# A decoder step on eight cores: the gated conv feed-forward with overlapped up-projection blocks, early residual loads and four PSUM bank pairs

### Which function is being tuned?

```python
def conv_ffn(h, past, w_up, w_conv, b_conv, w_down):
    up = h @ w_up                                   # 1024 -> 2 * 2816
    t = up.shape[1]
    full = jnp.concatenate([past.astype(up.dtype), up], axis=1)
    conv = b_conv + full[:, 0:t] * w_conv[0]
    for k in range(1, CONV_W):                      # CONV_W = 3
        conv = conv + full[:, k:k + t] * w_conv[k]
    gate, val = jnp.split(conv, 2, axis=-1)
    return (jax.nn.gelu(gate) * val) @ w_down, full[:, t:]

h2 = rms_norm(x, norm2_g) * (1 + scale_f) + shift_f
f, conv_new = conv_ffn(h2, conv_past, w_up, w_conv, b_conv, w_down)
x = x + gate_f * f
y = rms_norm(x, final_g)
```

### Which lines change?

The whole feed-forward phase is written anew. Up-projection blocks after the first begin two columns earlier and compute those two columns again, so that no values are carried; the decoding tokens are convolved from PSUM without a copy, with the past's part prepared once. The groups become blocks 0 and 1 with 7 token tiles, then 2, 3, 4 with 10 tiles. Weights have three slots and are loaded two columns ahead; the down-projection's are loaded in 11 pieces of two row blocks with names of their own, and `aT` has a name per column. All PSUM work rotates over four bank pairs. The residual is loaded a tile ahead, its addition and square are done in halves, and the conv state's transposes lie between the tiles. Removed lines are in the listing above, and here only the new ones are shown, without the unchanged parts of the down-projection.

```diff
+    UP = [(0, 512, 0, 0), (510, 512, 512, 2), (1020, 512, 1022, 2), (1530, 512, 1532, 2), (2040, 136, 2042, 2)]
+    GROUPS = [([0, 1], range(0, 7)), ([2, 3, 4], range(7, 17))]
...
+        NW = 3
...
+        def load_wdn(k0, k1):
+            P.dma("pool", wdn[:, k0:k1, :], cw(dr["wdn"][k0 * 128:k1 * 128, :]), writes=["wdn%d" % k for k in range(k0, k1)])
+        load_up(0)
+        load_up(1)
...
+        def banks():
+            p = rot[0] % 4
+            rot[0] += 1
+            return (2 * p, 2 * p + 1)
...
+            if ti < 4:
+                m = n - sk
+                for (c, ps, bkey, Ct, Ck, w0, w1, w2, bb) in info:
+                    P.op("act", lambda e, ps=ps, Ct=Ct, w2=w2, bb=bb: e.activation(Ct[:, 0:m], ps[:, sk:n], AF.Identity, bias=bb, scale=w2), reads=[bkey, "wc", "bcv"], writes=[Ck])
+                for (c, ps, bkey, Ct, Ck, w0, w1, w2, bb) in info:
+                    for d, w in ((1, w1), (2, w0)):
+                        a = 0 if sk else d
+                        P.op("dve", lambda e, ps=ps, Ct=Ct, w=w, a=a, d=d: e.scalar_tensor_tensor(Ct[:, a:m], ps[:, a + sk - d:n - d], w, Ct[:, a:m], ALU.mult, ALU.add),
+                             reads=[bkey, "wc", Ck], writes=[Ck])
...
+        def down_mm(t, bk, tail):
...
+            first = 22 - tail
+            for h in range(2):
+                for kc in range(first):
+                    mm(h, kc)
+            for h in range(2):
+                for kc in range(first, 22):
+                    mm(h, kc)
...
+        for gidx, (tiles, toks) in enumerate(GROUPS):
+            pend = []
+            for i in range(22):
+                r = (gidx * 22 + i) % NW
+                for n_, ti in enumerate(tiles):
+                    bk = banks()
+                    par = npar % 3
+                    npar += 1
+                    up_mm(i, ti, r, bk)
+                    up_conv(i, ti, bk, par)
+                    pend.append((i, ti, par))
+                    if len(pend) > 1:
+                        up_out(*pend.pop(0))
+                    if n_ == 0:
+                        if nload < 44:
+                            load_up(nload)
+                            nload += 1
+                        if gidx == 0 and 1 <= i < 12:
+                            load_wdn(2 * (i - 1), 2 * i)
+                        if i == 20:
+                            load_x1(toks[0])
+            while pend:
+                up_out(*pend.pop(0))
+            if gidx == 1:
+                for k in range(2):
+                    P.dma("sp", dr["pcv"][k].rearrange("(c p) -> p c", p=128), cvo[:, :, 0, k], reads=["cvo"])
+            prev = None
+            for t in toks:
+                bk = banks()
+                down_mm(t, bk, 2 if t == toks[0] else 0)
+                if prev is not None:
+                    down_out(*prev)
+                if t + 1 in toks:
+                    load_x1(t + 1)
+                prev = (t, bk)
+                if gidx == 1 and 8 <= t < 14:
+                    for c4 in range(2 * (t - 8), min(11, 2 * (t - 8) + 2)):
+                        b2 = banks()
...
+            down_out(*prev)
```

More of the change, by code:

```diff
@@ L1125, in ffn_phase, with col @@
+    GROUPS = [([0, 1], range(0, 7)), ([2, 3, 4], range(7, 17))]
+    def col(tok):
+        return tok - 896 if tok >= 896 else tok + 128
+    with contextlib.ExitStack() as ph:
+        NW = 3
         wug = [mk(ph, "wug%d" % i, [128, 8, 128], BF16) for i in range(NW)]
         wuv = [mk(ph, "wuv%d" % i, [128, 8, 128], BF16) for i in range(NW)]
-        def load_up(i, slot):
-            P.dma("pool", wug[slot][:], cw(dr["wup"][:, i * 128:(i + 1) * 128]), writes=["wug%d" % slot])
-            P.dma("pool", wuv[slot][:], cw(dr["wup"][:, DFF + i * 128:DFF + (i + 1) * 128]), writes=["wuv%d" % slot])
@@ L1131, in ffn_phase @@
[L1131 to L1142, removed]
@@ L1143, in ffn_phase @@
-        Ux = [mk(ph, "Ux%d" % i, [128, 16, 10]) for i in range(2)]
+        wdn = mk(ph, "wdn", [128, 22, D], BF16)
+        cvo = mk(ph, "cvo", [128, 44, 17, 2])
+        aT = mk(ph, "aT", [128, 22, 1280], BF16)
+        Cg = [mk(ph, "Cg%d" % i, [128, 512]) for i in range(3)]
+        Cv = [mk(ph, "Cv%d" % i, [128, 512]) for i in range(3)]
         x1t = [mk(ph, "x1t%d" % i, [128, D]) for i in range(2)]
         yt = [mk(ph, "yt%d" % i, [128, D]) for i in range(2)]
-        groups = [[0, 1], [2, 3, 4]]
@@ L1148, in ffn_phase, with load_up @@
[L1148 to L1162, removed]
+        def load_up(n):
+            i = n % 22
+            r = n % NW
+            P.dma("pool", wug[r][:], cw(dr["wup"][:, i * 128:(i + 1) * 128]), writes=["wug%d" % r])
+            P.dma("pool", wuv[r][:], cw(dr["wup"][:, DFF + i * 128:DFF + (i + 1) * 128]), writes=["wuv%d" % r])
@@ new lines, in load_wdn @@
+        def load_wdn(k0, k1):
+            P.dma("pool", wdn[:, k0:k1, :], cw(dr["wdn"][k0 * 128:k1 * 128, :]), writes=["wdn%d" % k for k in range(k0, k1)])
+        load_up(0)
+        load_up(1)
+        pv = pastT[:].rearrange("p c (n k) -> p c n k", k=2)
+        tpast = yt[0][:, 0:704].rearrange("p (c n) -> p c n", n=16)
+        w0b = wc[:, :, 0:1].to_broadcast([128, 44, 16])
+        w1b = wc[:, :, 1:2].to_broadcast([128, 44, 16])
+        P.op("dve", lambda e: e.tensor_tensor(tpast, pv[:, :, :, 1], w1b, ALU.mult), reads=["pastT", "wc"], writes=["yt0"])
@@ new lines, in ffn_phase @@
+        P.op("dve", lambda e: e.tensor_tensor(pv[:, :, :, 0], pv[:, :, :, 0], w0b, ALU.mult), reads=["pastT", "wc"], writes=["pastT"])
+        P.op("dve", lambda e: e.tensor_tensor(pv[:, :, :, 0], pv[:, :, :, 0], tpast, ALU.add), reads=["pastT", "yt0"], writes=["pastT"])
+        P.op("dve", lambda e: e.tensor_tensor(pv[:, :, :, 1], pv[:, :, :, 1], w0b, ALU.mult), reads=["pastT", "wc"], writes=["pastT"])
+        rot = [0]
+        def banks():
+            p = rot[0] % 4
+            rot[0] += 1
+            return (2 * p, 2 * p + 1)
@@ L1163, in up_s1, with up_mm @@
+        def up_mm(i, ti, r, bk):
+            c0, n, o0, sk = UP[ti]
+            for half, wsl in ((0, wug[r]), (1, wuv[r])):
+                wk = ("wug%d" if half == 0 else "wuv%d") % r
                 for k in range(8):
-                    P.op("pe", lambda e, k=k, bank=bank, wsl=wsl: e.matmul(pb[bank][:, 0:tn], wsl[:, k, :], h2T[:, k, t0:t0 + tn], start=(k == 0), stop=(k == 7)),
-                         reads=[wk, "B_dstT"], writes=["pb%d" % bank])
+                    P.op("pe", lambda e, k=k, half=half, wsl=wsl: e.matmul(pb[bk[half]][:, 0:n], wsl[:, k, :], h2T[:, k, c0:c0 + n], start=(k == 0), stop=(k == 7)),
+                         reads=[wk, "B_dstT"], writes=["pb%d" % bk[half]])
@@ L1166, in up_s1, with up_conv @@
+        def up_conv(i, ti, bk, par):
+            c0, n, o0, sk = UP[ti]
             info = []
@@ L1168, in up_s1 @@
                 c = i + 22 * half
-                bank = banks[half]
                 Ct = (Cg if half == 0 else Cv)[par]
[L1171 to L1191, removed]
-            else:
[L1194 to L1212, removed]
@@ L1273, in ffn_phase @@
-        so = [mk(ph, "cv_so%d" % i, [32, 512]) for i in range(2)]
-        for c in range(44):
-            bank = 4 + c // 4 % 4
-            P.op("pe", lambda e, c=c, bank=bank: e.transpose(pb[bank][0:32, (c % 4) * 128:(c % 4 + 1) * 128], cvo_s[:, c, :], ident[:]),
-                 reads=["cvo_s", "ident"], writes=["pb%d" % bank])
-            if c % 4 == 3:
-                c0 = c - 3
-                sx = so[(c // 4) % 2]; sk = "cv_so%d" % ((c // 4) % 2)
-                P.op("act", lambda e, sx=sx, bank=bank: e.copy(sx[:], pb[bank][0:32, :]), reads=["pb%d" % bank], writes=[sk])
-                P.dma("sp", dr["scvo"][:, c0 * 128:(c0 + 4) * 128], sx[:], reads=[sk])
+                info.append((c, pb[bk[half]], "pb%d" % bk[half], Ct, ("Cg%d" if half == 0 else "Cv%d") % par, wc[:, c, 0:1], wc[:, c, 1:2], wc[:, c, 2:3], bcv[:, c:c + 1]))
@@ new lines, in up_conv @@
+            if ti < 4:
[7 more added lines that the diff above has]
+                             reads=[bkey, "wc", Ck], writes=[Ck])
+            else:
+                for (c, ps, bkey, Ct, Ck, w0, w1, w2, bb) in info:
+                    u3 = ps[:, 0:n].rearrange("p (s j) -> p s j", j=8)
+                    P.op("act", lambda e, c=c, u3=u3: e.copy(cvo[:, c, :, :], u3[:, :, 6:8]), reads=[bkey], writes=["cvo"])
+                    P.op("act", lambda e, ps=ps, Ct=Ct, w2=w2, bb=bb: e.activation(Ct[:, 0:n], ps[:, 0:n], AF.Identity, bias=bb, scale=w2), reads=[bkey, "wc", "bcv"], writes=[Ck])
+                for (c, ps, bkey, Ct, Ck, w0, w1, w2, bb) in info:
+                    u3 = ps[:, 0:n].rearrange("p (s j) -> p s j", j=8)
+                    C3 = Ct[:, 0:n].rearrange("p (s j) -> p s j", j=8)
+                    P.op("dve", lambda e, u3=u3, C3=C3, w1=w1: e.scalar_tensor_tensor(C3[:, :, 1:8], u3[:, :, 0:7], w1, C3[:, :, 1:8], ALU.mult, ALU.add), reads=[bkey, "wc", Ck], writes=[Ck])
```

(60 more changed lines are left out.)

62 lines of the change are left out of this document (1 added, 61 removed).

### Where does the old version spend its time?

One profiled execution on the slowest core, in us unless ns is written; L12 is line 12 of the kernel. 1 busy time (PEld: TensorE's weight loads), 2 busy tenths in 40 slices (PEclk: granted clock), 3 DMA queues, 4 the chain that ended last, 5 costly groups with the idle time before them and its releaser, 6 DMA issues.

```text
span 1893.5 us, 26226 instructions; the slowest of 8 cores (1873.4 to 1893.5 us)
## 1 busy us (share of the span) xinstructions
PE 1147.3 (61%) x6276; PEld 584.0 (31%) x6276; DVE 920.6 (49%) x2237; ACT 610.8 (32%) x1104; POOL 513.6 (27%) x464
## 2 busy tenths in 40 slices
PE   0020554236244318659999885789897577886493
PEld 0020443123122103324444442333343233333241
DVE  0057516741555404534444364778623588885031
ACT  0010003651144406733333253445412244442012
POOL 0056511120000003431110363555412244442011
PEclk9999955558566658979999797999998788898797
DMA  6155982322300170044431774997523244448922
GB/s 26 20 53 51 94 177 90 123 67 82 91 23 23 15 72 4 1 45 40 37 30 14 156 212 90 121 115 69 54 84 95 23 45 46 46 48 21 34 99 84
DMA packets 269959, 124.08 MB, mean 66 GB/s; under 512 B 234145, under 2 KB 256161, under 8 KB 268946
## 3 DMA queue, kind: packets, MB, share of 16 engines
q0 software_dynamic: 187344, 54.01, 29.0%
q1 hardware_dynamic: 82466, 68.39, 17.8%
HBM read 147.78 MB, written 28.60 MB: 93 GB/s over the span
## 4 chain that ended last, share of the span: by engine, by line
PE 36%; DMA 19%; DVE 14%; issue 11%; ACT 9%; SPq 5%; POOL 4%; DVEq 0%; POOLq 0%; ACTq 0%
PE pb L1164 12%; DMA x1t<-x_scratch 5%; SPq L106 5%; PE pb L668 3%; PE pb L659 3%; DMA wdn<-w_down 3%; DMA wad<-w_ada 2%; POOL yt L1263 2%; PE pb L708 2%; PE pb L564 2%; ACT hT L428 2%; PE pb L482 2%; PE pb L662 2%; PE pb L671 2%; PE pb L665 2%
## 5 line engine op out<-in xcount | busy, mean ns | idle before, releaser
L1164 PE MATMUL pb<-hT,wug 128*128 128x512 bf16 (+1 forms) x880 | 199.7, 374 | 107.5 <-DVE carry L1181 32.9
L1164 PE MATMUL pb<-hT,wuv 128*128 128x512 bf16 (+1 forms) x880 | 190.9, 362 | 14.8 <-DVE Cg L1188 7.3
L1256 PE MATMUL pb<-wdn,aT 128*128 128x512 bf16 x748 | 168.0, 388 | 43.0 <-DVE yt L1261 28.6
L1211 POOL TENSOR_TENSOR aT<-Gg,Cv 128x512 bf16<-128x512 f32 (+1 forms) x110 | 124.7, 1134 | 231.5 <-DVE Cv L1200 72.1
L1164 PEld LDWEIGHTS pb<-hT,wug 128*128 128x128 bf16 x880 | 81.7, 103 | 211.4 <-issue 143.0
L1164 PEld LDWEIGHTS pb<-hT,wuv 128*128 128x128 bf16 x880 | 82.0, 102 | 113.5 <-issue 42.8
L1256 PEld LDWEIGHTS pb<-wdn,aT 128*128 128x128 bf16 x748 | 74.0, 100 | 136.7 <-issue 53.3
L317 PE MATMUL pb<-cT,wad 128*128 128x17 bf16 x384 | 36.9, 183 | 120.7 <-DMA wad<-w_ada 90.2
L1175 ACT ACTIVATE Cv<-pb,bcv,wc 128x512 f32<-128x512 f32 x88 | 68.7, 780 | 122.6 <-PE pb L1164 56.5
L1263 POOL TENSOR_TENSOR yt<-yt,x1t 128x1024 f32<-128x1024 f32 x17 | 39.8, 2342 | 186.3 <-DMA x1t<-x_scratch 175.9
L1175 ACT ACTIVATE Cg<-pb,bcv,wc 128x512 f32<-128x512 f32 x88 | 68.7, 781 | 63.1 <-PE pb L1164 59.8
(11 more groups left out here) (288 smaller groups left out, 2438.7 us busy)
## 6 DMA issues: line engine op xcount, KB each, us to landing
wad<-w_ada POOLq DMA_DIRECT2D x48, 256.0 KB, 5.6
wug<-w_up POOLq DMA_DIRECT2D x44, 256.0 KB, 4.7
wuv<-w_up POOLq DMA_DIRECT2D x44, 256.0 KB, 5.6
xt<-x SPq DMA_DIRECT2D x17, 512.0 KB, 4.8
xtB<-x SPq DMA_DIRECT2D x17, 512.0 KB, 5.8
x_scratch<-x1r SPq DMA_DIRECT2D x17, 512.0 KB, 3.9
x1t<-x_scratch SPq DMA_DIRECT2D x17, 512.0 KB, 4.0
y<-yt SPq DMA_DIRECT2D x17, 512.0 KB, 2.9
```

The costliest lines, as they stand in the source:

```text
L1164: P.op("pe", lambda e, k=k, bank=bank, wsl=wsl: e.matmul(pb[bank][:, 0:tn], wsl[:, k, :], h2T[:, k, t0:t0 + tn], start=(k == 0), stop=(k = ...
L1211: P.op("pool", lambda e: e.tensor_tensor(aT[:, i, t0 - a0:t0 - a0 + tn], G[:, 0:tn], Cvt[:, 0:tn], ALU.mult), reads=[Gk, "Cv%d" % par], wr ...
L1256: P.op("pe", lambda e, kc=kc, h=h, loc=loc, bank=bank: e.matmul(pb[bank][:], aT[:, kc, loc:loc + 128], wdn[:, kc, h * 512:(h + 1) * 512], ...
```

### How fast was the old version?

| what | value |
|---|---|
| time, median of 3 runs | 1884.61 us (1880.7 to 1889.96) |
| profiled execution, span of its slowest core (core 3) | 1893.5 us (all cores 1873.4 to 1893.5) |
| mean granted TensorE clock, by core | 0.828 to 0.836 |
| busy in the span: PE, DVE, ACT, POOL | 1147.3, 920.6, 610.8, 513.6 us |
| first up-projection matmul of the chain of waits | 1170.03 us |
| first down-projection stretch of the chain | 1365.00 us |
| last up-projection stretch of the chain | 1718.28 us |

### Faster or slower?

The kernel now needs 9.4% less time.

The new kernel takes 1710.5 us (median of 4 runs, 1709.76 to 1717.9) against 1887.28 us for the kernel before beside it: a ratio of 0.9065 with a 95% interval of 0.9027 to 0.9104, that is 177 us. The forecast was 1,735 us, in a range of 1,690 to 1,790. The profiled execution took 1717.9 us, and its slowest core (core 5) has a span of 1716.4 us; the core spans lie between 1692.9 and 1716.4 us.

What follows compares the result with a forecast made beforehand. With carries dropped, TensorE was taken as the limit in place of VectorE. 1,168 + 158 + 70 + 203 + 133 = 1,732 us of span, less 9, plus 12, gave 1,735 us, range 1,690 to 1,790.

Steps and rivals of the forecast that it cites:

- 1,168 us before the phase: Start of the feed-forward phase, near 1,168 us; only what follows was expected to change.
- First up-projection: Feed-forward's first stage: without carries about 6.0 us VectorE against 6.8 TensorE; separate down-weight names; 22 x 7.1 = 158 us, not 195.
- First down-projection and the turn: Second stage: seven tiles take 66 us, with edges 70; weights two ahead and four bank pairs should close the gap.
- Second up-projection: Third stage: TensorE about 8.7 us per column, VectorE similar with gaps; 22 x 9.2 = 203 us, against about 230 plus false start.
- Second down-projection: Last stage: residual load behind scattered conv output, TensorE stalls about 17 us; ten tiles about 133 us, against 165 for nine.
- The rival, TensorE at 1.2 GHz under full load: Both up-projections: 427 ns a matmul would bring about 2,045 us; strongest way to slower, with slower given 0.03.
- From span to time: Whole kernel: 1,732 us span, less 9 us for span over median, plus 12 us for edges, gives 1,735 us.

### Why the time fell, and why the forecast was right

The kernel became 177 us faster mainly because TensorE is no longer held back in the second up-projection, which fell from 284.4 to 185.7 us on core 3: 99 us, of which 70 are idle time of TensorE and 28 its own busy time at a granted clock that rose from 0.85 to 1.00. What held it back were VectorE's small passes, a chain of 352 waits on GpSimd of which one would do, and residual loads that came late on SyncE's queue.

By what each part measured in the whole kernel: putting the carries back into the new kernel cost 49 us, putting the residual's load back behind the store cost 41 us, and giving the kernel before one wait in place of 352 gained 16 us. Putting the old decoding block back on top of the carries gave 12 us more, which the intervals do not tell from nothing. Together these are 118 of 177 us; the other 59 were not isolated, and parts that are changed one at a time need not add up. For the second up-projection alone, on core 3: carries 34 us, the 352 waits 21, decoding block 14, residual backlog 11, two bank pairs 9, together 89 of 99 us.

The forecast added 1,168 us before the phase and four stages to a span of 1,732 us, and gave 1,735 us as the time; 1710.5 us were measured. It is built on core 3, where the span is 1707.1 us, and the 24.9 us of difference are 2.2 in the start, -2.8, 3.6, 17.3 and 4.6 in the four stages. Point by point:

- **First up-projection, 158 us forecast, 160.8 measured.** The size was right, in part by luck, and the reason half right. (The forecast's 22 x 7.1 is 156 and not 158.) It gave the 37 us of gain to the carries and to the down weights' loads, each of which it had waiting some 9.5 us for the one before. That number is a transfer's time from issue to landing; GpSimd itself stood for 8.0 us in three such waits, 3.0 at most. On the mean of cores 0, 3 and 5 the stage fell from 194.6 to 162.5 us. With the carries put back it was only 7 us longer, with the loads chained again only 5 us. Of 32 us gained, 20 were thus not isolated. On core 3 TensorE idled for 28 us in the old stage, 10.4 of them until VectorE was done, 9.7 until ScalarE was, and 7.2 until the next column's weights had landed, and for 4.3 us in the new one. Left as candidates are the weights two columns ahead, the third tile for Cg and Cv, and the shape of the weight loads. None of these was tried.
- **First down-projection and the turn, 70 us forecast, 66.4 measured.** The forecast said that weights two ahead and four bank pairs would close the gap behind it. The gap closed, but the runs show other reasons. TensorE stood there twice in the kernel before. The stop of 19.4 us came from one multiply with 355 waits: collapsing 352 of them in the kernel before, with its bank pairs and weights as they were, removed it and took 21 us off the stage behind. The stop of 11.1 us came from the last tile's late residual: it stayed with the waits collapsed (13.3 us), and came back in the new kernel with the residual's load behind the store (7.4 us). Four bank pairs were not needed for that: with two for the up-projection TensorE stood there for 0.9 us at most. Weights two ahead were not tried alone.
- **Second up-projection, 203 us forecast, 185.7 measured: the step that was off.** The forecast took 9.2 us a column, from about 8.7 for TensorE and about as much for VectorE with its gaps; 185.7 / 22 = 8.4 us were measured. Both terms were too large. A column takes TensorE 7.9 us where nothing holds it, as at the stage's start on core 3, where two columns begin at 1392.95 and 1400.81 us. VectorE is busy for 7.5 us a column: the two large passes of a tile take 1.60 us together and the next ones start 1.52 us after the first, and small ones overlap (five with durations of 1.00 us in all took 0.68). That VectorE's work held the old stage back was right: with the carries put back its busy time rose from 164 to 193 us, and the stage with it by 34 us. The old stage, which the forecast had at about 230 us and a false start, was 284.4 us.
- **Second down-projection, 133 us forecast, 128.4 measured.** The forecast said that loading one tile ahead covers only the first tile, since the second one's load still stands behind the scattered conv output, and that TensorE stalls for about 17 us. The mechanism was right. TensorE stalled for 12.9 us on core 3 and for 23.9 us on core 5, where the load waited 16.0 us in the queue and 37.8 us in transfer. Put back behind the store, the loads made a tile 11.2 us long in place of 9.5, and the kernel 41 us slower.
- **The rival, TensorE at 1.2 GHz under full load,** did not occur: the granted clock was 0.98 in the first up-projection and 1.00 through the second, against 0.97 and 0.85 in the kernel before. The lower clock stood where TensorE idled for 80 of 284 us.
- **From span to time** the forecast took 9 us off and added 12 for edges. The 12 were not needed; the slowest core's span, 1716.4 us, lies 5.9 us above the median of the timed runs.

### What carries over to other kernels?

Where an engine stands with no releaser in the profile, count the waits in front of its next instruction: a name with many readers can turn into hundreds of waits in a row (here 352), of which the last alone would do when one engine makes them all in order. Do not price them by the whole pause: here 7.4 of 29.7 us were a true wait. A vector engine's small passes are priced by the distance between starts (here 0.14 us and not 0.15 to 0.22), and which engine the others wait for, in each stage by itself, says what a removed pass is worth. A load that can be issued early must also stand ahead of whatever is slow on its queue: here one landed 54 us after the first of two scattered stores ahead of it was issued. Placing it ahead of them was not tried.
